# Last squares summed on VectorE, and small placements anew, in a fused three-layer transformer kernel

**Profiler page.** The page is one execution under the profiler, slowest core; times in us unless marked ns, Lnnn a source line. Parts: engine busy times, 40 slices in busy tenths (PEclk is TensorE's granted clock), DMA queues, the critical chain, the costliest instruction groups (busy, mean ns, idle before and its releaser), DMA issues.

```text
span 1658.1 us, 21037 instructions
## 1 busy us (share of the span) xinstructions
PE 1622.2 (98%) x8244; PEld 1319.2 (80%) x8244; DVE 1065.6 (64%) x1768; ACT 702.7 (42%) x1323; POOL 93.1 (6%) x99
## 2 busy tenths in 40 slices
PE   9999899999999999999999999999999999999997
PEld 6678678888678888888877888888787888888886
DVE  5688884547676555542358777767556777775735
ACT  4331442344453232232224476654224456664413
POOL 0043000000000000000000011100001001110001
PEclk9999999999999999999999999999999999999998
DMA  6442113323212223233214233322221323332221
GB/s 223 82 138 85 39 52 110 104 91 103 76 64 89 94 97 102 91 117 111 102 51 140 78 94 96 93 90 90 102 90 64 116 89 90 90 90 90 89 77 51
DMA packets 44658, 154.91 MB, mean 93 GB/s; under 512 B 6040, under 2 KB 6296, under 8 KB 44432
## 3 DMA queue, kind: packets, MB, share of 16 engines
q1 hardware_dynamic: 38736, 136.88, 24.2%
q0 software_dynamic: 5392, 15.34, 4.2%
q10 hardware_dynamic: 432, 1.35, 0.2%
HBM read 149.74 MB, written 3.80 MB: 93 GB/s over the span
## 4 chain that ended last, share of the span: by engine, by line
PE 81%; DVE 10%; ACT 5%; issue 3%; DMA 1%; POOL 0%; DVEq 0%; ACTq 0%; POOLq 0%
PE bank L319 23%; PE bank L324 23%; PE bank L322 23%; PE bank L363 10%; PE bank L367 2%; DVE WL L1370 1%; ACT MX L1275 1%; DVE AL L1384 1%; DVE XS L1384 1%; DVE G L1384 1%; DVE X L1439 1%; ACT WH L940 1%; ACT PW L1257 1%; DVE CEX L1972 0%; DVE UP L1535 0%
## 5 line engine op out<-in xcount | busy, mean ns | idle before, releaser
L319 PE MATMUL bank<-AH,WH 128*128 128x512 f32 x1352 | 539.6, 399 | 3.4 <-DVE WL L1370 1.4
L322 PE MATMUL bank<-AH,WL 128*128 128x512 f32 x1352 | 526.7, 390 | 0.0
L324 PE MATMUL bank<-AL,WH 128*128 128x512 f32 x1352 | 504.2, 390 | 0.9 <-DVE AL L1384 0.9
L1370 DVE TENSOR_TENSOR WL<-RAW,WH 128x1024 fp32r<-128x1024 f32 x235 | 285.8, 1219 | 159.7 <-ACT WH L940 159.6
L940 ACT ACTIVATE WH<-RAW 128x1024 fp32r<-128x1024 f32 x250 | 262.2, 1052 | 164.4 <-PE bank L319 160.9
L319 PEld LDWEIGHTS bank<-AH,WH 128*128 128x128 f32 x1352 | 253.8, 188 | 68.1 <-issue 8.7
L324 PEld LDWEIGHTS bank<-AL,WH 128*128 128x128 f32 x1352 | 253.4, 188 | 55.6 <-DVE AL L1384 1.8
L322 PEld LDWEIGHTS bank<-AH,WL 128*128 128x128 f32 x1352 | 254.0, 188 | 53.5 <-issue 3.4
L324 PE MATMUL bank<-OL,WH 128*128 128x512 f32 x256 | 94.5, 389 | 0.0
L1257 ACT ACTIVATE PW<-PW,ST 128x256 f32<-128x256 f32 (+1 forms) x128 | 60.1, 471 | 51.2 <-DVE ST L1953 51.2
L319 PE MATMUL bank<-OH,WH 128*128 128x512 f32 x192 | 76.4, 398 | 1.4 <-ACT OH L947 1.4
(11 more groups left out here) (290 smaller groups left out, 2352.1 us busy)
## 6 DMA issues: line engine op xcount, KB each, us to landing
RAW<-ws_dram SPq DMA_DIRECT2D x252, 512.0 KB, 3.2
A<-decay_rows POOLq DMA_DIRECT2D x16, 512.0 KB, 6.2
SUMS<-weight_rows POOLq DMA_DIRECT2D x16, 128.0 KB, 2.7
WSP<-weight_rows POOLq DMA_DIRECT2D x16, 128.0 KB, 2.8
out_dram<-X SPq DMA_DIRECT2D x8, 256.0 KB, 2.1
X<-x_dram SPq DMA_DIRECT2D x7, 256.0 KB, 6.7
bias_rows<-ROW POOLq DMA_DIRECT2D x1, 1536.0 KB, 34.2
STRIP<-bias_rows POOLq DMA_DIRECT2D x1, 1024.0 KB, 6.5
```

What stands on the lines that cost most here:

```text
L319: w = e.matmul(o, wh, hi(k), start=k == 0, stop=False, skip_group_check=True)
L322: w = e.matmul(o, wl, hi(k), start=False, stop=False, skip_group_check=True)
L324: w = e.matmul(o, wh, lo(k), start=False, stop=k == nk - 1, skip_group_check=True)
L1370: e.tensor_tensor(m.WL[:, j, :], m.RAW[:, j, :], m.WH[:, j, :].bitcast(F32), ALU.subtract).then_inc(*s["unit_split"].add(u))
```

**Timings so far.**

| what | before |
|---|---|
| median of 3 runs | 1661.61 us (1656.44 to 1661.91) |
| the profiled execution, and its span | 1659.41 us, 1658.1 us |
| TensorE busy (products) | 1622.2 us, 98% of the span, 8244 instructions |
| VectorE busy | 1065.6 us, 64% |
| ScalarE busy | 702.7 us, 42% |
| GpSimd busy | 93.1 us, 6% |
| mean granted clock of TensorE | 0.993 |
| the chain that ended last | TensorE 81%, VectorE 10%, ScalarE 5%, issue 3% |
| HBM | 93 GB/s over the span |

**Computes.**

```python
def _rmsnorm(x, g):
    y = x * lax.rsqrt(jnp.mean(x * x, axis=-1, keepdims=True) + EPS)
    return y * g

def first_block(x, mem, ...):
    h = _rmsnorm(x, norm_mix_pre)                  # "mix"
    x = x + _rmsnorm(_mixer_sublayer(h, ...), norm_mix_post)
    h = _rmsnorm(x, norm_mem_pre)                  # "mem"
    x = x + _rmsnorm(_memory_cross_attention(h, mem, ...), norm_mem_post)
    h = _rmsnorm(x, norm_ffn_pre)                  # "ffn"
    return x + _rmsnorm(_swiglu(h, w_gate_up, w_down), norm_ffn_post)

# mixer: proj = h @ w_in -> pool, q, k, v, index q / k / weights, two gates
#   mixed = einsum('bsgc,gcd->bsgd', pooled, pool_w)      four 128x128 products
#   8 heads: top-k mask and relative bias on the logits, softmax, p @ v
# memory: 4 heads over 256 memory rows, softmax, p @ v
# hybrid layer ends in layer_norm(alpha * x + out, ln_g, ln_b)
```

**Modification.**

- `total(..., joined=True)` in the three pre-norms: VectorE adds the last square to SUMS too, TensorE sums SUMS alone. In `group`, `between` comes after the low products of the last k, not before them.
- `parted` is a dense product with something done between its steps; the transposes of the index weights go in after 2 steps of pool tile 0, the feed-forward spread after 4 steps of gate tile 2. The two existing cases of it are written with it.
- The mixed tiles 0 to 2 use banks 4 to 6.
- First heads: the bias additions are split off the masks; the second head's come after the first head's normalising, and the copy of the first head's turned probabilities comes before the second head's maxima.
- The memory's value tiles use banks 7 and 1, its outputs banks 6 and 7 in turn; the order of two small pairs is swapped on ScalarE and VectorE.
- Two more fillers ahead of the last spread of each layer norm.

```diff
--- before.py
+++ after.py
@@ -338,6 +338,15 @@
         product(psum[b][0:how.get("cols", P), 0:n], hi, lo, nk, key, **how)
         emptied[b] = s[reader](*key)
 
+    def parted(hi, lo, nk, key, reader, at, between):
+
+        b = m.bank[key] = next_bank()
+        free(b)
+        product(psum[b][:, :], hi, lo, nk, key, ks=range(at), more=True)
+        between()
+        product(psum[b][:, :], hi, lo, nk, key, ks=range(at, nk))
+        emptied[b] = s[reader](*key)
+
     def group(hi, lo, nk, keys, reader, stage, between=None, before=None):
 
         m.bank.update((key, 2 + i) for i, key in enumerate(keys))
@@ -350,12 +359,12 @@
                 if k == 0:
                     free(2 + i)
                 product(psum[2 + i][:, :], hi, lo, nk, key, ks=[k], more=True, parts="h")
-            if between and k == nk - 1:
-                between()
             place["block"] = at
             e.wait_ge(*s["lo"](*stage, k))
             for i, key in enumerate(keys):
                 product(psum[2 + i][:, :], hi, lo, nk, key, ks=[k], more=True, parts="l")
+            if between and k == nk - 1:
+                between()
         for i, key in enumerate(keys):
             emptied[2 + i] = s[reader](*key)
 
@@ -372,14 +381,16 @@
         for i in range(n):
             mm(psum[5][:, 0:256], m.IDENT, m.CON[:, 0:256], True, True)
 
-    def total(key, n=KD, nt=NT):
-        e.wait_ge(*s["summed"](key, n - 2))
+    def total(key, n=KD, nt=NT, joined=False):
+
+        e.wait_ge(*s["summed"](key, n - 1 if joined else n - 2))
         free(7)
         for q in range(nt):
-            mm(psum[7][:, q:q + 1], m.SUMS[:, q * P:(q + 1) * P], m.ONEC, q == 0, False)
-        e.wait_ge(*s["squared"](key, n - 1))
-        for q in range(nt):
-            w = mm(psum[7][:, q:q + 1], m.SQ[:, (n - 1) % 2, q * P:(q + 1) * P], m.ONEC, False, True)
+            w = mm(psum[7][:, q:q + 1], m.SUMS[:, q * P:(q + 1) * P], m.ONEC, q == 0, joined)
+        if not joined:
+            e.wait_ge(*s["squared"](key, n - 1))
+            for q in range(nt):
+                w = mm(psum[7][:, q:q + 1], m.SQ[:, (n - 1) % 2, q * P:(q + 1) * P], m.ONEC, False, True)
         w.then_inc(*s["total"].add(key))
         emptied[7] = s["step"](key, "v")
 
@@ -431,17 +442,20 @@
 
     def mix_total():
         e.wait_ge(*s["con"]())
-        total("mix")
+        total("mix", joined=True)
 
     group(A_hi, A_lo, KD, [("ki",), ("qi", 0), ("qi", 1), ("k",)], "scaled", ("mix",), between=mix_total)
     dense(A_hi, A_lo, KD, ("v",), "scaled")
     spread("mix", 0)
-    e.wait_ge(*s["scaled"]("ki"))
-    for q in range(NT):
-        w = e.transpose(psum[2][:, q * 4:q * 4 + 4], m.kI[64:68, q * P:(q + 1) * P], m.IDENT[64:68, 64:68])
-    w.then_inc(*s["turned"].add("w"))
-    emptied[2] = s["indexed"]("w")
-    dense(A_hi, A_lo, KD, ("pool", 0), "scaled")
+
+    def turn_weights():
+        e.wait_ge(*s["scaled"]("ki"))
+        for q in range(NT):
+            w = e.transpose(psum[2][:, q * 4:q * 4 + 4], m.kI[64:68, q * P:(q + 1) * P], m.IDENT[64:68, 64:68])
+        w.then_inc(*s["turned"].add("w"))
+        emptied[2] = s["indexed"]("w")
+
+    parted(A_hi, A_lo, KD, ("pool", 0), "scaled", 2, turn_weights)
     e.wait_ge(*s["scaled"]("v"))
     free(5)
     for q in range(NT):
@@ -482,7 +496,7 @@
     index_scores(2, (0, 1))
     for g in range(4):
         e.wait_ge(*s["lo"]("pooled", g))
-        dense(lambda k: m.BH[:, g, :], lambda k: m.BL[:, g, :], 1, ("mixed", g), "lo", more=g < 3)
+        dense(lambda k: m.BH[:, g, :], lambda k: m.BL[:, g, :], 1, ("mixed", g), "lo", at=4 + g if g < 3 else None, more=g < 3)
     index_scores(2, (2, 3))
     poolgate(1)
     index_scores(3, (0, 1))
@@ -586,8 +600,8 @@
 
     keep_at_work(8)
     group(A_hi, A_lo, KD, [("qm", h) for h in range(4)], "scaled", ("mem",),
-          between=lambda: total("mem"))
-    vb = [next_bank(), next_bank()]
+          between=lambda: total("mem", joined=True))
+    vb = [7, 1]
     m.bank.update({("vm", 0): vb[0], ("vm", 1): vb[1]})
 
     def value_unit(v):
@@ -636,11 +650,12 @@
         e.wait_ge(*s["copied"]("pmt", h))
         e.wait_ge(*s["moved"]("mem", h))
         e.wait_ge(*s["scaled"]("vm", 1))
-        free(6)
+        o = 6 + h % 2
+        free(o)
         for b in range(2):
-            w = mm(psum[6][:, :], m.vM[:, b, h * P:(h + 1) * P], m.PMT[:, h % 2, b * T:(b + 1) * T], b == 0, b == 1)
+            w = mm(psum[o][:, :], m.vM[:, b, h * P:(h + 1) * P], m.PMT[:, h % 2, b * T:(b + 1) * T], b == 0, b == 1)
         w.then_inc(*s["values"].add("mem", h))
-        emptied[6] = s["lo"]("mematt", h)
+        emptied[o] = s["lo"]("mematt", h)
 
     value_unit(0)
     spread("mem", 0)
@@ -674,10 +689,11 @@
 
 
     group(A_hi, A_lo, KD, [("gate", 0), ("up", 0), ("gate", 1), ("up", 1)], "scaled", ("ffn",),
-          between=lambda: total("ffn"))
-    spread("ffn", 0)
+          between=lambda: total("ffn", joined=True))
+    parted(A_hi, A_lo, KD, ("gate", 2), "scaled", 4, lambda: spread("ffn", 0))
     for j in range(2, KF):
-        dense(A_hi, A_lo, KD, ("gate", j), "scaled")
+        if j > 2:
+            dense(A_hi, A_lo, KD, ("gate", j), "scaled")
         dense(A_hi, A_lo, KD, ("up", j), "scaled")
     for j in range(KD):
         dense(lambda k: m.DH[:, k, :], lambda k: m.DL[:, k, :], KF, ("down", j), "copied",
@@ -909,16 +925,11 @@
             mm(psum[6][:, :], m.CON[:, C_ONE:C_ONE + P], m.SUMS[:, :], True, True).then_inc(*s["total"].add("shift", L))
             emptied[6] = s["rstd"]("shift", L)
 
-        for j, at, between in ((KD - 2, 4, shift), (KD - 1, 2 * KD - 4, lambda: shifted_total(L, KD - 2))):
-            key = ("z", L, j)
-            b = m.bank[key] = next_bank()
-            free(b)
-            product(psum[b][:, :], O_hi, O_lo, 2 * KD, key, ks=range(at), more=True)
-            between()
-            product(psum[b][:, :], O_hi, O_lo, 2 * KD, key, ks=range(at, 2 * KD))
-            emptied[b] = s["updated"](*key)
+        parted(O_hi, O_lo, 2 * KD, ("z", L, KD - 2), "updated", 4, shift)
+        parted(O_hi, O_lo, 2 * KD, ("z", L, KD - 1), "updated", 2 * KD - 4, lambda: shifted_total(L, KD - 2))
         shifted_total(L, KD - 1)
         shifted_spread(L, 6, 56, "rest", s["step"]("rest off", L, 2))
+        keep_at_work(2)
         shifted_spread(L, 7, 44, "root", s["step"]("offset", L, KD - 1))
         if L == 0:
             keep_at_work(5)
@@ -1133,7 +1144,7 @@
 
     def mem_hi(h):
         e.wait_ge(*s["values"]("mem", h))
-        copy(m.MAH[:, h, :], m.psum[6][:, :], "hi", "mematt", h)
+        copy(m.MAH[:, h, :], m.psum[6 + h % 2][:, :], "hi", "mematt", h)
 
     mem_exponents(0)
     feed(vm + 4)
@@ -1141,8 +1152,8 @@
     mem_probs_out(0)
     feed(vm + 5)
     mem_exponents(2)
+    mem_probs_out(1)
     mem_hi(0)
-    mem_probs_out(1)
     feed(vm + 6)
     mem_exponents(3)
     mem_hi(1)
@@ -1451,6 +1462,8 @@
             if 0 < k < KD - 1:
                 update(before, Y, gain, k + 1)
             x_lo(stage, base, k)
+            if k == KD - 1:
+                add_square(stage, k)
             if k == 0:
                 update(before, Y, gain, 1)
             feed_group(first, k)
@@ -1463,6 +1476,7 @@
         if k % 2 == 0:
             feed(k // 2)
         x_lo("mix", Q_MIXPRE, k)
+    add_square("mix", KD - 1)
     feed(m.unit["v",] + 1)
     inverse_root("mix", 0, EPS1)
     feed(m.unit["v",] + 3)
@@ -1584,6 +1598,9 @@
             e.wait_ge(*s["scores"]("att", h, b))
             stt(m.PR[:, t, c:c + n], m.psum[b][:, 0:n], ATT_SCALE, m.MSK[:, c:c + n], ALU.mult, ALU.add).then_inc(
                 *s["masked"].add(h, b))
+
+    def biases(h):
+        t = h % 2
         near = m.PR[:, t, :].rearrange("p (a b) -> p a b", b=T)[:, :, 0:256]
         e.wait_ge(*s["masked"](h, 4))
         e.tensor_tensor(near, near, m.STRIP[:, h:h + 1, :].to_broadcast([P, 3, 256]), ALU.add)
@@ -1641,18 +1658,21 @@
     after("mask", 3)
     e.wait_ge(*s["strip"]())
     masks(0)
+    biases(0)
     maxima(0)
     att_gate(1)
     masks(1)
     normalise(0)
+    biases(1)
+    probs_out(0)
     maxima(1)
     query(2)
     feed(m.unit["q", 2] + 1)
-    probs_out(0)
     normalise(1)
     feed(m.unit["q", 2] + 2)
     att_lo(0)
     masks(2)
+    biases(2)
     probs_out(1)
     maxima(2)
     for h in range(3, 8):
@@ -1661,6 +1681,7 @@
         normalise(h - 1)
         att_lo(h - 2)
         masks(h)
+        biases(h)
         probs_out(h - 1)
         maxima(h)
     normalise(7)
@@ -1738,14 +1759,14 @@
         e.tensor_copy(m.PMT[:, h % 2, T:2 * T], m.psum[1][:, :]).then_inc(*s["moved"].add("mem", h))
 
     def mem_lo(h):
-        low(m.MAL[:, h, :], m.psum[6][:, :], m.MAH[:, h, :], "mematt", h)
+        low(m.MAL[:, h, :], m.psum[6 + h % 2][:, :], m.MAH[:, h, :], "mematt", h)
 
     feed(vm + 3)
     mem_logits(0)
     mem_normalise(0)
     feed(vm + 4)
     mem_logits(1)
-    for t in range(2):
+    for t in (1, 0):
```

**Forecast.** TensorE, busy for 98% of the span, was taken to bound the kernel. Terms 2.7 + 1.4 + 1.5 + 1.0 + 1.0 + 3.6 + 1.0 = 12.2 us took 1661.6 to 1649.4 us; predicted 1649.5 us, range 1644 to 1657 us.

**Effect.** The kernel now needs 0.5% less time.

| | before | after |
|---|---|---|
| median | 1659.90 us (6 runs, 1656.44 to 1661.91) | 1651.14 us (6 runs, 1649.82 to 1652.97) |
| ratio, with its 95% interval | | 0.995 (0.994 to 0.996) |
| profiled execution, its span | 1659.41 us, 1658.1 us | 1650.17 us, 1648.8 us |
| TensorE busy | 1622.2 us | 1617.4 us |
| TensorE idle (span less busy) | 35.9 us | 31.4 us |

The kernel is 8.8 us faster by the medians (0.53%), 9.3 us by the spans of the two profiles. The 9.3 us are 4.8 us of busy time and 4.5 us of waits.

A forecast was written before the change was run, and what follows sets the result against it.

The forecast's parts named there:

- The most likely outcome named: Whole kernel: faster by over 0.5%, chance 0.60; within 0.5% had 0.35, slower by over 0.5% had 0.05.
- First heads: First attention heads: bias addition leaves the path, copy comes earlier, most of 1.9 us of slow clock returns; net 3.6 us.
- The returning wait: First attention heads: the second head's maxima come some 0.7 us later, so a wait of about 1.2 us returns.
- Index weights: Gate weights' transposes: their 1.4 us wait for kI should vanish, since two steps of pool 0 come ahead.
- mixed tiles: Mixed tiles' 2.6 us wait for BL: 1.5 us goes, because the last still waits for its own pooled tile.
- Joined squares: Three pre-norms: each loses four one-column products of the last square, about 0.9 us; about 2.7 us in all.
- Feed-forward spread: Feed-forward norm: the spread's wait of up to 1.0 us for the root goes, giving 1.0 us.
- Memory's banks: Memory: the new banks give about 1 us, after a new short wait for bank 7.
- Clock: After the other gaps, outside the first heads: 1 us added for clock.

**Why the prediction was nearly right, and where it was not.**

The forecast was 1649.5 us in a range of 1644 to 1657; measured were 1651.14 us. Forecast were 12.2 us less, measured 8.8 by the medians and 9.3 by the spans. The time is only 1.6 us off because the forecast started from 1661.6 us, the median of three runs, where six gave 1659.90 us: that was luck, and the gain itself was put 3.4 us too high. The most likely outcome named, faster by over 0.5%, came by a hair, with 0.53% and an interval of 0.4 to 0.6%.

**The main cause.** The gain comes from short waits of TensorE that the change fills or removes, and from the half-clock stretches that followed some of them. The largest single part is the order in the first attention heads: with it alone the kernel before went from 1659.77 to 1656.60 us, 3.2 us. The rest comes from the mixer's and the memory's pre-norms, the index weights, the mixed tiles' banks and the fillers between the layers. Taking a part out of the changed kernel (1651.14 us) gave 1655.76 us for the joined squares, whose sums kept their new place behind the low products, and 1655.12 us for the banks. 3.2 + 4.6 + 4.0 us are more than the 8.8 us of the whole, so the parts don't add: the parts taken out also brought lower clock back, in one case over 400 us behind the edit. Over the windows of the profiles (70 to 84, 180 to 190 and 1234 to 1252 us) the lower clock cost at most 1.7, 1.7 and 3.4 us before; after, only the last of the three is left, with 1.6 us. The index weights and the memory's banks had no run of their own; what is said of them is read from the profiles.

**First heads, 3.6 us forecast: right in mechanism and size.** Named were the bias addition ahead of the first transposes, the copy behind maxima, query and split, a slow clock behind the gap, and a wait of 1.2 us that returns. The lead of the changed kernel grew by 3.77 us there, alone the order gave 3.2 us, and the granted clock between 180 and 190 us went from 0.83 to 1.00. The wait ahead of the first values fell from 2.64 to 0.61 us, and the values and logits from 6.23 to 4.6 us. The returning wait was too high: none is seen for the second head's probabilities, and one of 0.2 us for the third's. The wait ahead of the first transposes, for which the 0.96 us of the bias addition was taken, was only 0.57 us. The two errors work against each other in the sum, which helped it.

**Index weights, 1.4 us, and mixed tiles, 1.5 us: right in size, the second in part by luck.** The wait for kI, the tile that the index weights' transposes read, is gone (1.25 us of lead), and the stretch from pool tile 0 to the end of the top-k selection gave 1.45 us. The reason given for halving the mixed tiles' wait, that the last tile waits for its own pooled input, was not the one. All 2.6 us, 0.6 us of waiting for a bank ahead of the first mixed tile and the slow clock behind them went: the lead grew from 2.21 to 6.59 us, by 4.4 us. Of it 2.9 us were then lost again, because within 30 us TensorE caught up with VectorE: it waits 1.9 us at pool gate 2 for a merge and 0.8 us behind the pool gates for VectorE to read a gate's bank. Two more profiles with the same program up to there end this stage at leads of 2.10 and 4.12 us instead of 3.65, so 1.45 us is one draw from about 0 to 2 us. VectorE itself was 4.8 us ahead of its old times at the index scores of the mixed tiles' stage and 3.65 us at the end of the top-k selection. The 1.15 us between probably went in part to GpSimd: VectorE's timeline after the change, beside GpSimd's, with splits of weights on GpSimd at 89.75 and 92.57 us.

```profile
90.47 5.04 DVE L1395 SCALAR_TENSOR_TENSOR SC<-RL,wTM,SC 128x512 f32<-128x512 f32 x2
...
89.75 2.40 POOL L251 TENSOR_TENSOR WL<-RAW,WH 128x1024 fp32r<-128x1024 f32 x1 [3.37 <-ACT WH L951]
92.57 2.40 POOL L251 TENSOR_TENSOR WL<-RAW,WH 128x1024 fp32r<-128x1024 f32 x1 [0.42 <-ACT WH L951]
```

The same two instructions before, with hardly any GpSimd work beside them, and the next one, which then met a split of GpSimd's:

```profile
95.43 1.62 DVE L1384 SCALAR_TENSOR_TENSOR SC<-RL,wTM,SC 128x512 f32<-128x512 f32 x2 [0.98 <-ACT RL L1008]
97.08 2.37 DVE L1497 TENSOR_TENSOR SC<-SC,CON 128x128 f32<-128x128 f32 x1
...
96.84 2.46 POOL L251 TENSOR_TENSOR WL<-RAW,WH 128x1024 fp32r<-128x1024 f32 x1 [3.10 <-ACT WH L940]
```

Two instructions of VectorE took 5.04 us instead of 1.62 while GpSimd read and wrote its weights; in the three other profiles that have the mixed tiles' new banks they took 5.25 or 5.26 us.
The Trainium skill, "SBUF — State Buffer", section "SBUF: two separate sides", says that VectorE and GpSimd share a port pair as an exclusive lock, for which a VectorE instruction with two inputs in that memory has to wait while a GpSimd instruction that reads the memory holds it; the trace agrees, 5.04 against 1.62 us. That the lock is the reason was not tested by a run of its own.

**Joined squares, 2.7 us for three norms: right in two norms, wrong in the third.** The mixer's norm gave 0.95 us. The memory's stage gave 0.98 us for everything in it. In the feed-forward norm nothing came of it: the root starts on VectorE 8.40 us earlier than before, exactly the lead with which the stage began. The sums now stand behind the four low products, which take 0.9 us, as much as the column products that went, so the root gains nothing by the part; only TensorE does, and where TensorE waits for the root's chain that is worth nothing. Alone on the kernel before, the joined squares gave 1.5 us by the medians (1657.89 against 1659.41 us), in an interval from 2.7 us less to 1.2 us more; that profile shows 0.9 us in each of the first two norms and a fall of the clock in the third, behind a wait of 2.04 us.

**Feed-forward spread, 1.0 us: wrong.** This is the step that failed. It took TensorE's wait of 1.0 us ahead of the spread as the price of the stage. The limit is VectorE's chain from the root over the scaling of the first four tiles to that of gate tile 2, whose bank gate tile 3 needs. These are its first instruction and the scaling of gate tile 2, in the kernel before and in the changed one:

```profile
500.37 0.16 DVE L1408 TENSOR_SCALAR ST<-bank 128x4 f32<-128x4 f32 x1 [1.79 <-PE bank L363]
...
513.83 0.68 DVE L1434 TENSOR_TENSOR HG<-bank,RSTD 128x512 f32<-128x512 f32 x1
```
```profile
491.97 0.16 DVE L1419 TENSOR_SCALAR ST<-bank 128x4 f32<-128x4 f32 x1 [1.00 <-PE bank L372]
...
506.01 0.68 DVE L1445 TENSOR_TENSOR HG<-bank,RSTD 128x512 f32<-128x512 f32 x1
```

Before, TensorE came to gate tile 3 just as the bank came free, at 514.57 us. With the spread inside gate tile 2 the first wait went, the spread came 0.7 us later behind the root and the scalings 0.6 us later (14.04 us from row to row instead of 13.46), and TensorE waits 2.86 us at gate tile 3. The stage took 0.58 us more than before, where 1.9 us less was forecast with the joined squares. Putting the spread back gave the same time, 1651.25 us: the early wait is then 2.04 us, and the profiled run's clock halved behind it.

**Memory's banks, 1.0 us: wrong.** About 1.5 us of waits did go: the wait for the value tiles went from 0.7 to 0.4 us, and the one for turned probabilities ahead of an output is gone. This is its row in the kernel before:

```profile
437.90 1.96 PE L363 MATMUL bank<-PMT,vM 128*128 128x512 f32 x4 [1.22 <-DVE PMT L1738]
```

But 1.3 us came back: 0.35 us for bank 7, 0.5 us for the third head's probabilities, and 0.6 us in all for exponents where it had been 0.2. The forecast had only the first of these, the wait for bank 7. With the joined squares alone the memory's stage gave 0.9 us, so the banks' own share of the stage's 0.98 us is about nothing.

**Clock, 1.0 us: right in size, in a place for which no gain was named.** The lead grew by 0.89 us between the layers, where the two fillers stand: without them 1652.26 us, and a granted clock of 0.81 instead of 0.91 over 18 us. The interval of that median doesn't exclude that they bring nothing, but of eight profiles the four with fillers show 0.91 there and the four without 0.81. The last 0.55 us, in the last norm, were not forecast and are not explained: three other kernels with the same fillers lost 0.2 to 0.4 us over that stretch in their profiles.

The shortfall by the spans is 2.9 us: the memory's stage gave 0.9 us and the feed-forward's 2.5 us less than their terms, 3.4 us in all, and the end gave 0.55 us more.

**What to carry to other kernels.**

Before pricing a removed wait at its full length, look at what the same engine waits for next, and whether the engine that served the wait is itself the limit. Here 2.9 of 4.4 us gained on TensorE were lost within 30 us to VectorE, and a wait of 1.0 us came back as one of 2.9 us. On a kernel that keeps TensorE 98% busy a wait costs more than its length when the clock halves behind it, so a part tried alone and a part taken out of the whole can differ by 3 us (1.5 against 4.6 us here). Compare runs at the same mean clock as well as medians, and see that the edit undoes the whole part: here part of the difference is that the squares came back without their old place ahead of the low products. A gain of a microsecond in one stage of one profile needs a second profile: the same program differed by 2 us in one stage here.

**What the hardware showed that was not expected.**

- The clock's fall is not fixed by the length of the wait. Behind the same wait of 2.9 us at gate tile 3 the profiled run of the changed kernel kept full clock (1.00 between 508 and 518 us), while those with the banks in turn, without the fillers and without the joined squares showed 0.83, 0.87 and 0.66 there.
- The mean granted clock of one kernel varies from run to run, and the time with it: the changed kernel's six runs went from 1649.82 us at 0.997 to 1652.97 us at 0.994. The Trainium skill, "TensorE: Matmul & The Clock Gate", section "What's actually happening", says that the number of slow products at a kernel's start varies from run to run of the same kernel; these runs show that the mean over the whole kernel varies too.
- Four float32 products of one column take about 0.9 us of TensorE, as much as four of 512 columns in float32r (0.90 us from the start of the memory norm's low products to what follows them). The weight loads of such eight rows are busy for 1.08 us, which points to the loads, and not the one column, as what a column sum costs; no run tried it.
- Beside a split on GpSimd a VectorE instruction shows the lost time as its own duration, not as idle time: 0.29 us became 2.37 us in the kernel before, and two of 0.75 us became 5.04 us after. An idle column doesn't tell of it; the mean duration does.
